# Spreading the four S5 blocks over the dilated stage, two pairs of PSUM banks for the gated unit, and a moved copy of pooled tiles

## The chip, the cores and the metric

The kernel runs on one core of a Trainium2 chip. The metric is the device time of one execution in microseconds. Three runs of the kernel before took 3672.01, 3675.7 and 3679.05 us (median 3675.7).

## The reference, cut to what matters

Two transformer-like blocks run one after the other on a sequence of 1024 tokens with 1024 features. The change lies in the second block, whose input projection feeds four branches:

```python
proj  = rmsnorm_2(x, g) @ w_in             # pool | dilated qkv | stick-breaking qkv | S5
y_pool = pool_mixer(u_pool, pool_w, pool_scale)   # 4 windows: moving mean minus u, times a 128x128 matrix, times a scale
y_dil  = dilated_attention(qkv_dil)               # 3 groups of heads, dilations 1, 4, 16; merged by log-sum-exp
y_sb   = stick_breaking_attention(qkv_sb)
y_s5   = s5_mixer(u_s5, ...)
# s5_mixer: a complex diagonal recurrence h = lam*h + B u over 1024 steps, y = gelu(Re(C h) + d*u),
#           gl = y @ w_glu (512 x 1024);  y = gl[:, :512] * sigmoid(gl[:, 512:])      <- "the gated unit"
merged = sum_b sigmoid(xn @ w_gate[b]) * (y_b @ w_branch[b])
```

S5 is computed in chunks of 8 steps, so the recurrence becomes a matrix product into the state, a scan over 128 chunks and a matrix product out of it. Its 32 groups of channels are done in four blocks m = 0..3 of eight groups.

## The kernel before, in words

Every engine has its own program in order; they meet only through semaphores. There is no planner: the order of each engine's program is written out by hand.

**The projections** (class `Projections`, run by `project_all`). 35 pairs of 128 columns of `w_in` and `w_gate`, t = 0..34. Each pair is seven products i = 0..6 (a fast matrix multiplication with sums and differences of operands), each product 12 matmuls in hi and lo halves, into a PSUM bank taken in a ring of eight: `bank(t, i)` is bank (place of (t, i) + 5) mod 8. ScalarE (ACT) casts weights to their hi half (`cast`, L3163), a cast needing a slot that TensorE (PE) has finished with (ring of seven). It also copies bank (t, 0) away (L3204) and applies the sigmoid of finished gate tiles (L3177). GpSimd (POOL) makes the lo halves. VectorE (DVE) makes the sums and gathers the results.

The pooling of the four windows g is woven in at the pairs t = `POOL_AT[g]` = 20, 23, 26, 29. DVE makes the moving means in pair `POOL_AT[g]`; PE multiplies them by the 128x128 matrix (L3399) in the next pair, `POOL_AT[g]` + 1, right after product 3, into the banks (t, 0) and (t, 1) of that pair, which have been read by then. ACT copies these two banks out with the scale (L3209, counted in `pool_out`). In the kernel before it does so in pair `POOL_AT[g]` + 2, behind that pair's L3204, and so after PE has finished product 0 of that pair. PE's product 1 of that pair reuses the first of the two banks and waits for `pool_out`, product 2 the second.

**The dilated stage** (function `dilated`). 24 blocks of attention j = 0..23 run as a software pipeline over 28 steps, then 11 steps merge the three groups: 39 steps. PE in step j: transposes of values (L3487), scores of block j (L3522, banks 3 and 4), transposes of block j-2 (L3533), outputs of block j-3 (L3548, bank 7). DVE in step j: bias and maximum of block j (L3582 to L3588), a copy of j-2 (L3596), the normalisation of j-3 (L3604, `o_made`). ACT: exponentials of j-1 (L3662), logarithms (L3683) in steps 10, 18 and 26. In the merging steps PE only transposes (L3566). Bank 2 holds the transposed values (`v_taken` counts their copies), banks 0 and 1 are S5's.

**S5** (class `S5Core`) is laid into these steps: on every engine, S5's part of a step comes after the attention's part of the same step. For block m, at step `at_in[m]` PE multiplies into the state (`inputs`, L4320); in the next step DVE multiplies by cosines and sines (`turn`, L4376), and in the one after it adds and scans (`scan`, L4380, L4381, L4387). POOL turns the scan back (`make_state`, L4434, six operations). At step `at_out[m]` PE multiplies out of the state (`outputs`, L4333 and L4336), and in the next step ACT applies the gelu (L4413). POOL's program is one queue: it issues the DMAs that load S5's operands (L4468, L4522, L4523, L4527, L4529), makes the state, stores gelu's result to DRAM (`store`, L4453, eight DMAs) and brings it back in another layout (`back`, L4458), block after block, and then loads the gated unit's weights (L4464).

The gated unit is eight pieces of work i = 0..7 (four column tiles times two halves of the sequence), here called halves. Half i: at step `at_glu[i]` PE makes the value part (L4350), one step later the gate part; then ACT makes the sigmoid of the gate (L4420) and DVE multiplies (L4394). Half 0 waits until all four blocks are back from DRAM (`y_back`). In the kernel before all halves use the banks 0 (value) and 1 (gate), so half i waits until the multiplication of half i-1 is done:

```python
                else:
                    pe.wait_ge(self.glu_done, i)
```

The steps were `at_in` (3, 6, 9, 12), `at_out` (8, 11, 14, 17), `at_glu` (21, 24, 27, 30, 32, 34, 36, 38).

Of the kernel before, what the change touches and what calls it, by code (L numbers as in the profile page):

```python
# [10 lines left out]
ACT = mybir.ActivationFunctionType  # L11
# [8 lines left out]
NB = T // P  # L20
NBA = TA // P
BANK = 512
# [16 lines left out]
class Count:  # L39


    def __init__(self, sem):
        self.sem, self.base = sem, 0
# [2818 lines left out]
Y_POOL, Y_DIL, Y_SB, Y_S5, Y_TILES = 0, 4, 6, 10, 14  # L2862
# [6 lines left out]
S5_L = 8  # L2869
S5_N = T // S5_L  # L2870
# [111 lines left out]
class Projections:  # L2982
# [170 lines left out]
    def scalar(self, act, left_saved):  # L3153
        nc = self.c.nc

        def cast(t, i):
            _, s = self.entry(t, i)
            self.slot_free(act, t, i)
            if i in (0, 1, 6):
                self.wait_raw(act, t, i // 6)  # L3160
            else:
                act.wait_ge(self.s_made, 4 * t + {3: 1, 4: 2, 2: 3, 5: 4}[i])
            nc.scalar.copy(self.w_hi[:, s, :], self.source(t, i)).then_inc(self.hi_made, 1)  # L3163

        def cast_op(n, at):
            for k in range(self.H):
                act.wait_ge(self.op_sum, at + k + 1)
                nc.scalar.copy(self.ops[n][0][:, k], self.sums[n][:, k]).then_inc(self.op_hi, 1)

        def post(t, part):  # L3170
            _, kind, _ = self.pairs[t][part]
            if kind == "plain":
                return
            act.wait_ge(self.u_made, self.N * t + (4, 7)[part])
            view = self.out(t, part)
            if kind == "sigmoid":
                nc.scalar.activation(view, view, ACT.Sigmoid).then_inc(self.posted, 1)  # L3177
            elif kind == "scale":
                nc.scalar.mul(view, view, float(SB_E) ** -0.5).then_inc(self.posted, 1)
            else:  # L3180
                if self.pairs[t - 1][0][1] == "steps":
                    act.wait_ge(self.stored[(t - 1) % 2], self.stored_by[t - 1])
                nc.scalar.copy(self.by_step(part), view.rearrange("p h n -> p (h n)").rearrange("p (k s) -> p s k", s=S5_L)).then_inc(self.posted, 1)

        H = self.H
        cast(0, 0)
        cast(0, 1)
        cast(1, 0)
        cast(1, 1)
        cast(0, 2)  # L3190
        cast_op(5, 0)
        cast_op(3, 2 * H)
        cast(0, 3)
        cast_op(4, 3 * H)
        cast(0, 4)
        act.wait_ge(left_saved, 16)
        for t in range(len(self.pairs)):
            more = t + 1 < len(self.pairs)
            if more and t:
                cast(t + 1, 0)  # L3200
            act.wait_ge(self.used, self.place[t, 0] + 1)
            if t:
                act.wait_ge(self.u_made, self.N * (t - 1) + 2)
            nc.scalar.copy(self.p1[:, :], self.bank(t, 0)).then_inc(self.p1_copied, 1)  # L3204
            if t - 2 in self.POOL_AT:
                g = self.POOL_AT.index(t - 2)
                act.wait_ge(self.pool_mixed, g + 1)
                for n in range(2):
                    nc.scalar.activation(self.pool_sums[1 - self.last_sum[g]][:, n * BANK:(n + 1) * BANK], self.bank(t - 1, n), ACT.Copy,  # L3209
                                         scale=self.pool_scale[:, g:g + 1]).then_inc(self.pool_out, 1)  # L3210
            if t == 0:
                cast_op(6, 5 * H)
                cast(0, 5)
                cast(0, 6)
            if more and t:
                cast(t + 1, 1)
            if t:
                post(t - 1, 1)
            if more:
                for i in (2, 3, 4):  # L3220
                    cast(t + 1, i)
            post(t, 0)
            if more:
                for i in (5, 6):
                    cast(t + 1, i)
        post(len(self.pairs) - 1, 1)

    def vector(self, dve, x_scale):
# [198 lines left out]
def dilated(c, io, proj, skewed, pool_kept, s5, rooms, heads, yT, spare, ident):  # L3427


    nc = c.nc  # L3430
# [20 lines left out]
    def block_tokens(dil, b):  # L3451
# [12 lines left out]
    scored, scores_read, max_made, exp_made, turned, t_dve, t_act, pv, o_made, row_made, done = (  # L3464
        c.sem("dil_" + n) for n in ("scores", "scores_read", "max", "exp", "t", "t_dve", "t_act", "pv", "o", "row", "done"))
# [6 lines left out]
    qk_loaded = [c.sem(f"dil_qk{n}") for n in range(3)]  # L3472
    v_loaded = [c.sem(f"v_in{s}") for s in range(2)]
    v_turned, v_taken, heads_loaded = c.sem("v_turned"), c.sem("v_taken"), c.sem("sb_heads01")
    core = S5Core(c, io, s5, rooms, yT, (3, 6, 9, 12), (8, 11, 14, 17), (21, 24, 27, 30, 32, 34, 36, 38), v_loaded[1])

    def turned_at(step):
        return [(j, step - at) for j, at in enumerate(TURN_AT) if at <= step < at + 2]
# [812 lines left out]
class S5Core:  # L4291


    def __init__(self, c, io, s5, rooms, yT, at_in, at_out, at_glu, after):
        self.c, self.s5, self.rooms, self.yT = c, s5, rooms, yT
        self.at_in, self.at_out, self.at_glu, self.after = at_in, at_out, at_glu, after
        self.glu = io["s5_w_glu_2"][0].rearrange("(k p) n -> p k n", p=P)
        work = yT[:, Y_S5:Y_S5 + 4, :].rearrange("p m t -> p (m t)").rearrange("p (j x) -> p j x", x=BANK)
        self.x, self.gs, self.yy = work[:, 0:4, :], work[:, 4:6, :], work[:, 6, :]
        (self.v_summed, self.x_made, self.x_ready, self.g_ready, self.s_ready, self.summed, self.out, self.y_back, self.glu_summed, self.glu_gated,  # L4300
         self.glu_done, self.zeroed) = (c.sem("s5_" + n) for n in ("v_sum", "x_made", "x_ready", "g", "state_ready", "sum", "out", "y_back", "glu_sum",
                                                                   "glu_gated", "glu_done", "zeroed"))
        self.in_loaded, self.out_loaded, self.y_stored = ([c.sem(f"s5_{n}{m}") for m in range(4)] for n in ("in", "mats", "stored"))
        self.glu_loaded = [c.sem(f"s5_glu_loaded{s}") for s in range(2)]
        self.steps = at_glu[-1] + 5

    def pe(self, pe):
        nc, c, r = self.c.nc, self.c, self.rooms
# [31 lines left out]
        def gate_rows(i, piece):  # L4340
            t, n = divmod(i, 2)
            if piece == 0:
                if i == 0:
                    pe.wait_ge(self.y_back, 16 * 4)
                    pe.wait_ge(self.out, 4)
                else:
                    pe.wait_ge(self.glu_done, i)
                pe.wait_ge(self.glu_loaded[t % 2], 32 * (t // 2 + 1))
            for part, k in [(part, k) for part in range(2) for k in range(4)][4 * piece:4 * piece + 4]:
                last = nc.tensor.matmul(c.ps[:, part, :], r.cs[:, t % 2, part, k, :], r.y_rows[:, k, n * BANK:(n + 1) * BANK], start=(k == 0), stop=(k == 3))  # L4350
            if piece == 1:
                last.then_inc(self.glu_summed, 1)

# [11 lines left out]
    def dve(self, dve):  # L4365
        nc, c, x, gs, decay = self.c.nc, self.c, self.x, self.gs, self.s5["decay"]
        tt = nc.vector.tensor_tensor
# [23 lines left out]
        def multiply(i):  # L4391
            t, n = divmod(i, 2)
            dve.wait_ge(self.glu_gated, i + 1)
            tt(self.yT[:, Y_S5 + t, :].rearrange("p (k s) -> p s k", s=S5_L)[:, 4 * n:4 * n + 4, :], c.ps[:, 0, :].rearrange("p (s k) -> p s k", k=S5_N),  # L4394
               self.rooms.room[:, i % 2, 0:BANK].rearrange("p (s k) -> p s k", k=S5_N), ALU.mult).then_inc(self.glu_done, 1)

        for step in range(self.steps):
# [10 lines left out]
    def act(self, act):  # L4408
        nc, c, chunk, y_dram = self.c.nc, self.c, self.rooms.chunk, self.s5["y"]

        def gelu(m):
            act.wait_ge(self.summed, m + 1)
            nc.scalar.activation(chunk[:, 8 * m:8 * m + 8, :].rearrange("p (i g) k -> p g i k", g=2),  # L4413
                                 c.ps[:, 0:2, :].rearrange("p b (i k) -> p b i k", k=S5_N), ACT.Gelu_apprx_tanh).then_inc(self.out, 1)

        def sigmoid(i):
            act.wait_ge(self.glu_summed, i + 1)
            if i >= 2:
                act.wait_ge(self.glu_done, i - 1)
            nc.scalar.activation(self.rooms.room[:, i % 2, 0:BANK], c.ps[:, 1, :], ACT.Sigmoid).then_inc(self.glu_gated, 1)  # L4420

        for step in range(self.steps):
            for m in range(4):
                if step == self.at_out[m] + 1:
                    gelu(m)
            for i, at in enumerate(self.at_glu):
                if step == at + 2:
                    sigmoid(i)
            yield
# [371 lines left out]
```

## Time and profile before

| | |
|---|---|
| profiled execution | 3676.02 us |
| its span, first to last instruction | 3674.2 us |
| mean granted TensorE clock | 0.951 |
| median of three runs | 3675.7 us |
| PE busy | 3357.6 us (91%) |
| DVE, ACT, POOL busy | 2117.6, 1301.7, 1305.1 us |

The span minus these busy times is idle time of the engine. The projections lie at about 1600 to 2300 us from the span's start, the dilated stage at about 2318 to 2584 us. In listings of an engine in order of time the columns are start, duration, engine, line, operation, tiles, shapes and count; the bracket gives the idle time before it and what ended it.

### The profile page before, as it was taken

The page shows a single profiled execution, that of the slowest core. Times are in us where ns is not written, and L with a number is a line of the kernel's source. Part 1 is how long each engine was busy: PE and PEld are TensorE (multiplying, and loading weights), DVE is VectorE, ACT ScalarE, POOL GpSimd, SP SyncE. Part 2 cuts the span into 40 slices and gives each one's busy share as a digit, 9 for nine tenths or more (in the row PEclk, how much of TensorE's full clock was granted, in tenths as well). Part 3 has the DMA queues.
Part 4 walks back from the last instruction along what each step waited for, and adds up shares of the span by engine and source line. Part 5 has one row for each costly group of instructions (what it writes and reads, how often), then busy time and mean ns, then how long its engine had stood idle before and what let it go on. Part 6 is the DMA issues. An engine that isn't in the chain of part 4 may idle for free. (4 is left out here: it accounts for less than half of the span.)

```text
span 3674.2 us, 43848 instructions
## 1 busy us (share of the span) xinstructions
PE 3357.6 (91%) x16295; PEld 2678.2 (73%) x16295; DVE 2117.6 (58%) x3004; ACT 1301.7 (35%) x2268; POOL 1305.1 (36%) x1052
## 2 busy tenths in 40 slices
PE   5699999989899999959999999778889989999998
PEld 3577777776688888748888777664557767888887
DVE  5346664555876768873333544554455466555586
ACT  3523333143433334422223333242652243222344
POOL 4111212112655520155444544360434235444111
PEclk8799999889999999979999999779999999999999
DMA  8621112133232346223664343642015523233553
GB/s 257 218 61 44 61 46 89 48 109 97 81 111 92 115 155 220 84 68 119 124 126 125 105 136 115 184 144 79 31 55 155 174 83 107 92 113 101 193 185 98
DMA packets 343085, 422.66 MB, mean 115 GB/s; under 512 B 22006, under 2 KB 249794, under 8 KB 341322
## 3 DMA queue, kind: packets, MB, share of 16 engines
q1 hardware_dynamic: 335752, 396.03, 34.6%
q0 software_dynamic: 6400, 16.94, 1.7%
q10 hardware_dynamic: 722, 6.89, 0.5%
q8 instruction: 131, 2.15, 0.2%
q14 instruction: 80, 0.66, 0.1%
HBM read 296.16 MB, written 122.98 MB: 114 GB/s over the span
## 5 line engine op out<-in xcount | busy, mean ns | idle before, releaser
L2350 POOL TENSOR_TENSOR up_w_lo<-up_w_sum,up_w_hi 128x512 fp32r<-128x512 f32 x176 | 247.4, 1434 | 328.5 <-ACT up_w_hi L2326 326.6
L3339 POOL TENSOR_TENSOR px_w_lo<-px_w_sum,px_w_hi 128x512 fp32r<-128x512 f32 x140 | 208.2, 1516 | 292.0 <-ACT px_w_hi L3163 292.0
L2350 POOL TENSOR_TENSOR up_w_lo<-up_raw,up_w_hi 128x512 fp32r<-128x512 f32 x132 | 201.4, 1541 | 128.7 <-ACT up_w_hi L2326 128.7
L1926 ACT CAST down_hi<-down_room 128x1024 fp32r<-128x1024 f32 x154 | 161.0, 1051 | 210.7 <-PE ps L2206 137.7
L1930 DVE TENSOR_TENSOR down_lo<-down_room,down_hi 128x1024 fp32r<-128x1024 f32 x154 | 190.0, 1239 | 73.4 <-ACT down_hi L1926 72.0
L2326 ACT CAST up_w_hi<-up_w_sum 128x512 fp32r<-128x512 f32 x176 | 99.7, 614 | 322.1 <-DVE up_w_sum L2339 322.1
L768 PE MATMUL ps<-h_hi,stream_hi 128*128 128x512 f32 (+1 forms) x488 | 185.3, 380 | 24.6 <-POOL stream_lo L743 17.4
L2556 PE MATMUL ps<-h_hi_at,up_w_lo 128*128 128x512 f32 x704 | 191.3, 394 | 15.7 <-POOL up_w_lo L2350 15.7
L2556 PE MATMUL ps<-h_hi_at,up_w_hi 128*128 128x512 f32 x704 | 192.8, 396 | 7.5 <-ACT up_w_hi L2326 7.5
L2556 PE MATMUL ps<-h_lo_at,up_w_hi 128*128 128x512 f32 x704 | 190.2, 392 | 0.0
L3163 ACT CAST px_w_hi<-px_w_sum 128x512 fp32r<-128x512 f32 x140 | 79.9, 617 | 304.0 <-DVE px_w_sum L3245 303.9
L768 PE MATMUL ps<-h_hi,stream_lo 128*128 128x512 f32 (+1 forms) x488 | 185.1, 379 | 0.0
L768 PE MATMUL ps<-h_lo,stream_hi 128*128 128x512 f32 (+1 forms) x488 | 184.3, 378 | 0.0
L3385 PE MATMUL ps<-xn_hi_at,px_w_hi 128*128 128x512 f32 x560 | 153.2, 396 | 31.6 <-ACT px_w_hi L3163 14.1
L2168 POOL TENSOR_TENSOR down_room<-down_room 128x512 f32<-128x512 f32 x20 | 40.3, 2015 | 391.7 <-ACT down_room L1963 390.6
L2206 PE MATMUL ps<-down_hi 128*128 128x512 f32 x616 | 167.7, 394 | 3.3 <-ACT down_hi L1926 3.3
L3339 POOL TENSOR_TENSOR px_w_lo<-px_raw,px_w_hi 128x512 fp32r<-128x512 f32 x105 | 136.1, 1312 | 87.5 <-ACT px_w_hi L3163 87.5
L2556 PEld LDWEIGHTS ps<-h_hi_at,up_w_lo 128*128 128x128 f32 x704 | 133.5, 190 | 45.3 <-POOL up_w_lo L2350 17.7
L2206 PE MATMUL ps<-down_hi,down_lo 128*128 128x512 f32 x616 | 165.3, 390 | 0.0
L2206 PE MATMUL ps<-down_lo,down_hi 128*128 128x512 f32 x616 | 164.6, 389 | 0.0
L2556 PEld LDWEIGHTS ps<-h_hi_at,up_w_hi 128*128 128x128 f32 x704 | 134.0, 191 | 38.0 <-ACT up_w_hi L2326 9.2
L3385 PE MATMUL ps<-xn_hi_at,px_w_lo 128*128 128x512 f32 x560 | 152.0, 394 | 5.5 <-POOL px_w_lo L3339 5.5
(605 smaller groups left out, 8187.1 us busy)
## 6 DMA issues: line engine op xcount, KB each, us to landing
up_raw<-in_w_up SPq DMA_DIRECT2D x88, 512.0 KB, 4.1
down_room<-hid_kept SPq DMA_DIRECT2D x154, 256.0 KB, 2.8
hid_kept<-up_out SPq DMA_DIRECT2D x44, 512.0 KB, 3.5
down_room<-in_w_down SPq DMA_DIRECT2D x88, 256.0 KB, 4.3
px_raw<-in_w_in SPq DMA_DIRECT2D x38, 512.0 KB, 5.2
proj_kept<-xT SPq DMA_DIRECT2D x34, 512.0 KB, 6.0
px_raw<-in_w_gate SPq DMA_DIRECT2D x32, 512.0 KB, 5.2
gates_kept<-xT SPq DMA_DIRECT2D x32, 512.0 KB, 6.0
```

What stands on the lines that cost most here:

```text
L768: ins = nc.tensor.matmul(ps[:, self.bank + q % 2, 0:size], w[:, i % 2, k * P:(k + 1) * P], r[:, k, at:at + size], start=(x == 0), stop=(x ...
L1926: nc.scalar.copy(hi[:, u % R], both(u)).then_inc(hi_made, 1)
L1930: nc.vector.tensor_tensor(lo[:, u % R], both(u), hi[:, u % R].bitcast(F32), ALU.subtract).then_inc(rest_made, 1)
L2168: step(nc.gpsimd.tensor_tensor(total(half), sq(half, k - 1) if k == (H + 1 if half else 1) else total(half), sq(half, k), ALU.add))
L2206: ins = nc.tensor.matmul(bank(q, j), a[:, u % R, n, j * P:(j + 1) * P], b[:, u % R, 1 - n, :], start=(k == 0 and r == 0), stop=(k == KH - ...
L2326: nc.scalar.copy(w_hi[:, s, :], source(t, i)).then_inc(hi_made, 1)
L2350: nc.gpsimd.tensor_tensor(w_lo[:, s, :], source(t, i), w_hi[:, s, :].bitcast(F32), ALU.subtract).then_inc(lo_made, 1)
L2556: ins = nc.tensor.matmul(bank(t, i), wp[:, s, k * P:(k + 1) * P], op[:, k], start=(r == 0 and k == 0), stop=(r == 2 and k == H - 1))
L3163: nc.scalar.copy(self.w_hi[:, s, :], self.source(t, i)).then_inc(self.hi_made, 1)
L3339: nc.gpsimd.tensor_tensor(self.w_lo[:, s, :], self.source(t, i), self.w_hi[:, s, :].bitcast(F32), ALU.subtract).then_inc(self.lo_made, 1)
L3385: ins = nc.tensor.matmul(self.bank(t, i), wp[:, s, k * P:(k + 1) * P], op[:, k], start=(r == 0 and k == 0), stop=(r == 2 and k == H - 1))
```

## The change

The copies of pooled tiles move from behind L3204 of pair `POOL_AT[g]` + 2 to the end of ACT's part of pair `POOL_AT[g]` + 1. The steps of S5's blocks and of the gated unit's halves get new numbers. The halves from 1 on alternate between the banks (7, 2) and (0, 1), half 0 stays in (0, 1); half 1 waits for the attention's last use of banks 7 and 2, and half i from 2 on waits for the multiplication of half i-2.

```diff
@@ Projections.scalar
-            if t - 2 in self.POOL_AT:
-                g = self.POOL_AT.index(t - 2)
-                act.wait_ge(self.pool_mixed, g + 1)
-                for n in range(2):
-                    nc.scalar.activation(... self.bank(t - 1, n), ACT.Copy, scale=...).then_inc(self.pool_out, 1)
...
             if more:
                 for i in (5, 6):
                     cast(t + 1, i)
+            if t - 1 in self.POOL_AT:
+                g = self.POOL_AT.index(t - 1)
+                act.wait_ge(self.pool_mixed, g + 1)
+                for n in range(2):
+                    nc.scalar.activation(... self.bank(t, n), ACT.Copy, scale=...).then_inc(self.pool_out, 1)
@@ dilated
-    core = S5Core(c, io, s5, rooms, yT, (3, 6, 9, 12), (8, 11, 14, 17), (21, 24, 27, 30, 32, 34, 36, 38), v_loaded[1])
+    core = S5Core(c, io, s5, rooms, yT, (2, 6, 10, 14), (8, 12, 16, 20), (24, 27, 29, 31, 33, 35, 37, 39), v_loaded[1], (o_made, v_taken))
@@ S5Core.__init__
+        self.glu_banks = [(0, 1)] + [((7, 2), (0, 1))[i % 2] for i in range(7)]
@@ S5Core.pe, gate_rows
                 if i == 0:
                     pe.wait_ge(self.y_back, 16 * 4)
                     pe.wait_ge(self.out, 4)
+                elif i == 1:
+                    pe.wait_ge(self.ends[0], 3 * NB)
+                    pe.wait_ge(self.ends[1], 20)
                 else:
-                    pe.wait_ge(self.glu_done, i)
+                    pe.wait_ge(self.glu_done, i - 1)
...
-                last = nc.tensor.matmul(c.ps[:, part, :], ...
+                last = nc.tensor.matmul(c.ps[:, self.glu_banks[i][part], :], ...
```

The sigmoid and the multiplication read the banks of their half in the same way.

## Rows read from the trace of the kernel before

**Rows 1.** Busy time of each engine, 1800 to 1900: PE, PEld, DVE, ACT, POOL, PEclk

```profile
1800.00:1900.00 100.00, 100.00 (x442) 82.81 (x442) 37.19 (x56) 26.40 (x45) 49.46 (x38) 1.00 0.59 124
```

**Rows 2.** Waits of PE, 1615 to 2320: total us, times, longest

```profile
PE ps L3385 <- ACT px_p L3204: 7.3, 4, 1.8
```

**Rows 3.** PE in order of time around the first pooled tile

```profile
2047.75 1.07 PE L3385 MATMUL ps<-xn_hi_at,px_w_lo 128*128 128x512 f32 x4
2050.64 1.16 PE L3385 MATMUL ps<-xn_hi_at,px_w_hi 128*128 128x512 f32 x4 [1.83 <-ACT px_p L3204]
```

**Rows 4.** ACT in order of time, the same stretch

```profile
2046.13 0.62 ACT L3163 CAST px_w_hi<-px_raw 128x512 fp32r<-128x512 f32 x1 [0.30 <-PE ps L3385]
2048.85 0.62 ACT L3163 CAST px_w_hi<-px_raw 128x512 fp32r<-128x512 f32 x1 [2.10 <-PE ps L3385]
...
2049.85 1.27 ACT L3209 ACTIVATE xT<-ps,vec 128x512 f32<-128x512 f32 x2
```

**Rows 5.** PE in order of time, dilated stage, 2315 to 2590

```profile
2333.57 1.12 PE L3533 MATMUL ps<-ident,dil_lg 128*128 128x128 f32 x4
...
2343.68 3.39 PE L4320 MATMUL ps<-s_chunk,s_bm 128*64 128x128 f32 x32 [3.83 <-DMA s_cs<-s_cs_scratch]
...
2374.78 1.19 PE L4333 MATMUL ps<-s_chunk,s_room 128*128 128x128 f32 x4
...
2402.59 0.68 PE L4333 MATMUL ps<-s_chunk,s_room 128*128 128x128 f32 x4 [1.91 <-POOLq L4448]
...
2407.70 0.65 PE L3487 MATMUL ps<-ident,dil_tokens 128*128 128x128 f32 x4
...
2416.96 3.68 PE L4320 MATMUL ps<-s_chunk,s_bm 128*64 128x128 f32 x32 [5.92 <-DMA s_cs<-s_cs_scratch]
...
2456.82 1.20 PE L4333 MATMUL ps<-s_chunk,s_room 128*128 128x128 f32 x4 [8.31 <-issue]
...
2466.03 1.11 PE L3487 MATMUL ps<-ident,dil_tokens 128*128 128x128 f32 x4
...
2491.16 6.49 PE L4350 MATMUL ps<-s_y_rows,s_cs 128*128 128x512 f32 x8 [5.86 <-DMA s_y_rows<-s_y_scratch]
```

**Rows 6.** DVE in order of time, dilated stage

```profile
2352.08 2.47 DVE L4376 TENSOR_TENSOR yT<-ps,s_cs 128x512 f32<-128x512 f32 x4
...
2360.02 2.62 DVE L4387 TENSOR_TENSOR_SCAN yT<-vec,yT 128x128 f32<-128x128 f32 x8
...
2582.44 1.08 DVE L4394 TENSOR_TENSOR yT<-ps,s_room 128x512 f32<-128x512 f32 x1 [7.86 <-ACT s_room L4420]
```

**Rows 7.** POOL in order of time, dilated stage

```profile
2455.41 1.26 POOL L4434 TENSOR_TENSOR s_room<-s_room,yT 128x512 f32<-128x512 f32 x1
2474.20 4.20 POOL L4453 DMA_DIRECT2D s_y_scratch<-s_chunk  x8 [17.53 <-ACT s_chunk L4413]
...
2481.96 0.55 POOL L4458 DMA_DIRECT2D s_y_rows<-s_y_scratch  x1
```

**Rows 8.** ACT in order of time, dilated stage

```profile
2411.62 1.02 ACT L4413 ACTIVATE s_chunk<-ps 128x1024 f32<-128x1024 f32 x1
```

**Rows 9.** Groups of PE's instructions, 2491.1 to 2585: busy, mean ns, idle before

```profile
L4350 PE MATMUL ps<-s_y_rows,s_cs 128*128 128x512 f32 x128 | 62.1, 633 | 15.5 <-DVE yT L4394 9.7 <-DMA s_y_rows<-s_y_scratch 5.9
L3548 PE MATMUL ps<-yT 128*128 128x64 f32 x80 | 11.1, 300 | 0.0
...
L3533 PE MATMUL ps<-ident,dil_lg 128*128 128x128 f32 x16 | 2.7, 327 | 1.3 <-issue 1.3
L3522 PE MATMUL ps<-xT 64*128 64x128 f32 x32 | 2.3, 285 | 0.0
L3533 PE MATMUL ps<-ident,yT 128*128 128x128 f32 x16 | 2.1, 276 | 0.0
```

**Rows 10.** Busy time of each engine, two stretches: PE, PEld, DVE, ACT, POOL, PEclk

```profile
2456.00:2466.00 10.00, 9.18 (x48) 7.44 (x48) 0.00 (x0) 0.00 (x0) 0.67 (x1) 0.50 0.01 4
...
2529.00:2582.00 53.00, 44.56 (x112) 19.56 (x112) 24.29 (x58) 7.17 (x12) 1.49 (x2) 1.00 0.15 54
```

More of the change, by code:

```diff
@@ L3204, in scalar @@
             nc.scalar.copy(self.p1[:, :], self.bank(t, 0)).then_inc(self.p1_copied, 1)
-            if t - 2 in self.POOL_AT:
-                g = self.POOL_AT.index(t - 2)
-                act.wait_ge(self.pool_mixed, g + 1)
-                for n in range(2):
-                    nc.scalar.activation(self.pool_sums[1 - self.last_sum[g]][:, n * BANK:(n + 1) * BANK], self.bank(t - 1, n), ACT.Copy,
-                                         scale=self.pool_scale[:, g:g + 1]).then_inc(self.pool_out, 1)
             if t == 0:
@@ L3225, in scalar @@
                     cast(t + 1, i)
+            if t - 1 in self.POOL_AT:
+                g = self.POOL_AT.index(t - 1)
+                act.wait_ge(self.pool_mixed, g + 1)
+                for n in range(2):
+                    nc.scalar.activation(self.pool_sums[1 - self.last_sum[g]][:, n * BANK:(n + 1) * BANK], self.bank(t, n), ACT.Copy,
+                                         scale=self.pool_scale[:, g:g + 1]).then_inc(self.pool_out, 1)
         post(len(self.pairs) - 1, 1)
@@ L4291, with __init__ @@
 class S5Core:
-    def __init__(self, c, io, s5, rooms, yT, at_in, at_out, at_glu, after):
+    def __init__(self, c, io, s5, rooms, yT, at_in, at_out, at_glu, after, ends):
         self.c, self.s5, self.rooms, self.yT = c, s5, rooms, yT
-        self.at_in, self.at_out, self.at_glu, self.after = at_in, at_out, at_glu, after
+        self.at_in, self.at_out, self.at_glu, self.after, self.ends = at_in, at_out, at_glu, after, ends
         self.glu = io["s5_w_glu_2"][0].rearrange("(k p) n -> p k n", p=P)
@@ L4345, in gate_rows @@
                     pe.wait_ge(self.out, 4)
+                elif i == 1:
+                    pe.wait_ge(self.ends[0], 3 * NB)
+                    pe.wait_ge(self.ends[1], 20)
                 else:
-                    pe.wait_ge(self.glu_done, i)
+                    pe.wait_ge(self.glu_done, i - 1)
                 pe.wait_ge(self.glu_loaded[t % 2], 32 * (t // 2 + 1))
             for part, k in [(part, k) for part in range(2) for k in range(4)][4 * piece:4 * piece + 4]:
-                last = nc.tensor.matmul(c.ps[:, part, :], r.cs[:, t % 2, part, k, :], r.y_rows[:, k, n * BANK:(n + 1) * BANK], start=(k == 0), stop=(k == 3))
+                last = nc.tensor.matmul(c.ps[:, self.glu_banks[i][part], :], r.cs[:, t % 2, part, k, :], r.y_rows[:, k, n * BANK:(n + 1) * BANK], start=(k == 0), stop=(k == 3))
             if piece == 1:
@@ L4393, in multiply @@
             dve.wait_ge(self.glu_gated, i + 1)
-            tt(self.yT[:, Y_S5 + t, :].rearrange("p (k s) -> p s k", s=S5_L)[:, 4 * n:4 * n + 4, :], c.ps[:, 0, :].rearrange("p (s k) -> p s k", k=S5_N),
+            tt(self.yT[:, Y_S5 + t, :].rearrange("p (k s) -> p s k", s=S5_L)[:, 4 * n:4 * n + 4, :], c.ps[:, self.glu_banks[i][0], :].rearrange("p (s k) -> p s k", k=S5_N),
                self.rooms.room[:, i % 2, 0:BANK].rearrange("p (s k) -> p s k", k=S5_N), ALU.mult).then_inc(self.glu_done, 1)
@@ L4419, in sigmoid @@
                 act.wait_ge(self.glu_done, i - 1)
-            nc.scalar.activation(self.rooms.room[:, i % 2, 0:BANK], c.ps[:, 1, :], ACT.Sigmoid).then_inc(self.glu_gated, 1)
+            nc.scalar.activation(self.rooms.room[:, i % 2, 0:BANK], c.ps[:, self.glu_banks[i][1], :], ACT.Sigmoid).then_inc(self.glu_gated, 1)
         for step in range(self.steps):
```

## The prediction

> **What bounds the kernel now.** I read the windows first: where is PE busy all the time, and where not? In the projections it is busy 100 of 100 us at the full clock [rows 1], so there any time that PE waits is time of the kernel. The waits of PE there come next: 7.3 us in four equal waits, named after ACT's copy L3204 [rows 2]. Then the two engines side by side in order of time, for what the named line hides. Around the first pooled tile, PE ends a product at 2048.66 (2047.75 and four matmuls of 0.23) and starts the next at 2050.64 [rows 3]. ACT issues the pooled copies at 2049.85, 1.27 us for two, and PE starts when the first of them is through [rows 4]: the wait is for L3209, behind L3204, not for L3204.
>
> In the dilated stage no engine is full. I read PE in order of time and take each gap with its releaser [rows 5]. PE's program is one queue for attention and S5, so a gap before an S5 product holds up the attention behind it, on every engine. The chain that ends the stage is S5's: load of the operands, product in, scan, state on POOL, product out, gelu, through DRAM and back, then the gated unit. PE reaches the gated unit 5.86 us before the last block is back, and the unit starts at 2491.16 [rows 5]; its last multiplication ends at 2583.52 [rows 6]. So two numbers make the stage: when the unit starts, and the 92.4 us from there to the end.
>
> **Pooled copies.** Moved to the end of the pair before, they follow the cast at 2046.13, which ends at 2046.75; the next cast cannot start before 2048.85, and ACT has 2.10 us free in between [rows 4]. The matrix product that they read stands three of the pair's products earlier on PE, so `pool_mixed` holds nobody. The two copies take 1.27 us and end at about 2048.0, before PE wants the bank at 2048.66. Behind them on ACT stands only that cast, which is not reached. POOL's lo half and the store of the tile (SP) start no later than now. The cover is 0.7 us; if it were gone, the wait would be the copies' overhang, below the present 1.83. Term: -4 x 1.83 = -7.3 us, in a stretch where PE has no other wait to fall into. Bounds: 0 and -7.3.
>
> **When the gated unit starts.** Four effects, in the order of the chain.
>
> (a) Block 0's product in moves from step 3 to step 2. Its operands land at 2343.68 whatever step asks for them, since POOL's DMAs ahead of it are the same. Step 2 ends at 2334.7, so PE now waits 9.0 us in place of 3.83 [rows 5], and step 3 (2334.7 to 2339.85, the start of the wait: 5.2 us) is done after it. Product out 0 stays at step 8, so it comes 5.2 us later.
>
> (b) DVE's share of a block is 2.47 us for the turn and 3.8 us for sums and scan (they end at 2362.6, the scan alone 2.62) [rows 6]. The scan now falls in step 4, ahead of block 5 of the attention, which has two parts (its maxima cover two tiles); until now it stood in step 5, ahead of a block with one part and beside PE's second product in. PE in steps 5 and 6 waits for `scores_read` and for the turned copies behind the turn and the scan. Bounds: 0, if PE's other work covers it, and 6.3, if it covers none; I take 4.0, nearer the upper end, because PE has no S5 product in steps 3 to 5 now. Product out 0 then starts at 2374.78 + 5.2 + 4.0 = about 2384.
>
> (c) From out 0 to out 3 the chain goes through POOL's queue (loads, store, make_state), which has the same list of work. Out 3 waits 8.31 us, put down to "issue": POOL's last make_state ends at 2456.67 [rows 7] and PE starts at 2456.82 [rows 5]. So the chain, not PE, sets this pace, and spacing the steps by four only fills the gaps with attention: 5.92 us before the fourth product in, 8.31 and 1.91 us before out 3 and out 1 [rows 5]. I carry the delay of 9.2 through and take 1 off for a shorter wait of the DMAs. Three of the four products out run at the low clock: out 3 takes 9.2 us (2456.82 to 2466.03), out 1 5.1 us (2402.59 to 2407.70) [rows 5], at granted 0.50 of 2.4 GHz, the 1.2 GHz level [rows 10]. I take the same three; each one more or less is 4.1 us.
>
> (d) Gelu 3 moves from step 18, where the logarithm with its own table load runs ahead of it, to step 21. Until now the store behind it starts 8.2 us after out 3 ended (2466.03 to 2474.20) [rows 5, 7]; gelu 1, without a logarithm, ends at 2412.64, 4.9 us after its product [rows 5, 8]. That is 3 us sooner. From the last store to the unit's start the queue is the same.
>
> Sum: 5.2 + 4.0 - 1 - 3 = +5.2, start at about 2496.4. PE has by then finished step 24's attention (at about 2489) and waits some 7 us, as it waits 5.86 now. Bounds: the three slow products out at the high clock, 3 x 4.1 = -12.3, gives -7; the fourth at the low clock and a second collision like (b), +8.6, gives +14.
>
> **From the start to the end.** Of the 92.4 us, PE spends 62.1 in the unit's matmuls, and these stay [rows 9]. The unit's half 0 now stands at step 24 instead of 21, so attention of three steps moves ahead of it, into the stretch in which S5's chain runs anyway: three of five groups of outputs (11.1 x 3/5 = 6.7), three of four groups of transposes (4.8 x 3/4 = 3.6), all scores (2.3) and the idle 1.3 between them [rows 9]: -13.9 us. The waits for the multiplication, 9.7 us [rows 9], go: half i writes banks that were read a whole half (some 7.2 us) earlier. What is new is half 1's wait for the last output (`o_made`): one DVE operation of 0.42 us after PE's last output, about 0.7 us; nothing is queued behind it on PE but the unit and the short merging transposes. What could be late next is DVE with the merge and the multiplications; it was busy 24.3 of the last 53 us [rows 10], and that work is now spread over about as long, so DVE stays ahead. The weights for halves 4 and 6 are loaded when halves 1 and 3 are done, two halves before their use, as now. Term: -13.9 - 9.7 + 0.7 = -22.9 us. Bounds: -13.2 (the waits stay) and -25 (the first pieces, now 6.49 us where others take 3.6, lose their slow ones in part).
>
> **Sum.** 3676.0 (the profiled execution: span 3674.2 and 1.8 around it; 0.3 above the median) - 7.3 + 5.2 - 22.9 = 3651.0. The next stage starts from the last multiplication and moves with it.
>
> **A rule that speaks against it.** In the trace the single pair of banks costs PE 9.7 us in waits with DVE's multiplication as the releaser [rows 9], and the sum takes them out. The Trainium skill ("TensorE: Matmul & The Clock Gate", section "HAM oscillation — how this bites in real kernels") reports for one thin matmul kernel that adding PSUM double-buffering gave no further gain. By that, the second pair of banks would bring nothing here; the trace disagrees, since its waits name the buffer's reader.
>
> **The rivals.**
> - *Higher clock.* The products out all run at the high clock: 12.3 us sooner, 3639. For it: out 1 did so. Against: three of four did not, and long gaps stand ahead of them. 0.14.
> - *Slipping chain.* DVE and POOL collide in more than one block and the fourth product out is slow too: the start slips by +14 in place of +5, 3660. For it: S5's queue on POOL has little slack. Against: the attention blocks 8 to 15 have one part and leave DVE room. 0.12.
> - *Second banks bring nothing.* The waits stay in another form (sigmoid or multiplication too late by ACT's or DVE's order): -13.2 in place of -22.9, 3661. 0.04.
> - *Pooled copies bring nothing.* Stores or loads set the end of the projections: 3658. Against: PE full there [rows 1]. 0.03.
> - *Slower.* Place: the unit itself. Without its waits, its 16 pieces run at the 1.2 GHz level, as the first does (6.49 us against 3.6): 15 x 2.9 = 43.5 more, 3694. It decides from nine slow pieces on (9 x 2.9 = 26, all that is gained). Against: 1.00 granted from 2529 to 2582, PE busy 44.6 of 53 us [rows 10]; less idle time has nowhere in these rows gone with a lower clock. 0.04.
>
> **How the numbers follow.** The forecast, 3651, has 0.60, with its own range 3644 to 3658; the rivals have 0.37, and 0.03 goes to two of the small ones together, which would end near the time of before. What a measurement of this kernel can tell from no change is 0.2%, 7.4 us. Faster by more, below 3668.3: 0.60 + 0.14 + 0.12 + 0.04 + 0.03 = 0.93; within: 0.03; slower: 0.04. The range for 8 in 10 reaches from the higher clock (3639) to the slipping chain (3660), a little beyond both for the unknown part of (b): 3637 to 3664.
>
> **What would show it.** Pooled copies: no wait of PE before the product that follows them, and L3209 ahead of L3204 in ACT's order. (a): a wait of about 9 us before the first L4320. (b): the first L4333 at about 40 us after that product, not 31 (all times less 7.3 for the earlier stage). (c): no wait before out 3; POOL without large gaps between the second and the last make_state. (d): one L4453 about 5 us after the last product out. The end: no wait of L4350 for L4394, and about 69.5 us from the unit's first matmul to the last multiplication. It would be wrong if the unit started earlier than before (the chain was not bound as I say), if its pieces ran at the low clock, or if waits for L4394 stayed.

## The result and the profile after

The changed kernel takes 3638.49 us (median of 4 runs, 3635.2 to 3643.51), the kernel before in the same comparison 3673.86 us (4 runs, 3670.46 to 3679.05). The ratio is 0.9904, 95% interval 0.9887 to 0.9921: 35 us gone, where 25 were forecast. The time lies inside the range, at its lower edge, and outside the forecast's own 3644 to 3658. The profiled execution after took 3643.51 (span 3641.7) beside 3676.02 (3674.2) before, so the two traces differ by 32.5 us of span, and the table accounts for them. The forecast of 3651.0 was for a profiled execution; of the 12.5 us between it and the median, 7.5 are found in the table, and 5.0 are the distance of the profiled execution, the slowest of the four, from their median.

| | before | after | difference |
|---|---|---|---|
| up to the first copy L3204 of the projections (no changed code) | 1615.5 | 1620.3 | +4.9 |
| projections, first to last L3204 | 679.8 | 669.9 | -9.9 |
| dilated stage, from its first L3487 (t0) to the next stage's first L3830 | 262.8 | 236.8 | -26.0 |
| of these: t0 to the gated unit's first matmul | 166.0 | 166.8 | +0.8 |
| and from there to L3830 | 96.75 | 69.96 | -26.8 |
| rest of the span | | | -1.4 |

The +4.9 lies ahead of everything that was edited, so it belongs to the execution and not to the change. (t0 is 2325.14 before and 2320.20 after. In the experiments times "after t0" are compared, since the starts differ by such amounts.)

**Pooled copies.** PE's waits in the projections after (total us, times, longest), ACT in order of time around the first pooled tile, and PE in the same stretch:

```profile
PE ps L3385 <- POOL px_w_lo L3339: 12.8, 2, 7.4
PE ps L3385 <- DVE xn_lo_at L3250: 9.5, 1, 9.5
```

```profile
2051.06 0.62 ACT L3163 CAST px_w_hi<-px_raw 128x512 fp32r<-128x512 f32 x1 [0.31 <-PE ps L3385]
2051.59 1.26 ACT L3224 ACTIVATE xT<-ps,vec 128x512 f32<-128x512 f32 x2
2053.78 0.62 ACT L3163 CAST px_w_hi<-px_raw 128x512 fp32r<-128x512 f32 x1 [0.94 <-PE ps L3385]
```

```profile
2052.67 1.07 PE L3385 MATMUL ps<-xn_hi_at,px_w_lo 128*128 128x512 f32 x4
2053.58 1.07 PE L3385 MATMUL ps<-xn_hi_at,px_w_hi 128*128 128x512 f32 x4
```

The group with L3204 [rows 2] is no longer in the list (the two groups shown took 13.0 and 9.6 us before). The copies (now L3224) stand behind the cast and still leave ACT 0.94 us before the next one; PE's groups follow each other at 0.91 us where it waited 1.83 [rows 3].

**The dilated stage.** PE in order of time after (start, us, engine, line, operation, count, idle before and its releaser). The edit shifts line numbers: L4320 is now L4321, L4333 is L4334, L4350 is L4354.

```profile
2337.14 3.68 PE L4321 MATMUL ps<-s_chunk,s_bm 128*64 128x128 f32 x32 [7.40 <-DMA s_cs<-s_cs_scratch]
...
2359.60 1.30 PE L3522 MATMUL ps<-xT 64*128 64x128 f32 x8 [2.41 <-DVEq L3585]
...
2379.31 0.68 PE L4334 MATMUL ps<-s_chunk,s_room 128*128 128x128 f32 x4 [0.42 <-DVE yT L4380]
...
2404.38 1.20 PE L4334 MATMUL ps<-s_chunk,s_room 128*128 128x128 f32 x4 [2.89 <-DVE yT L4380]
...
2432.47 1.20 PE L4334 MATMUL ps<-s_chunk,s_room 128*128 128x128 f32 x4 [2.84 <-POOLq L4452]
...
2461.47 1.90 PE L3548 MATMUL ps<-yT 128*128 128x64 f32 x16
2463.20 0.66 PE L4334 MATMUL ps<-s_chunk,s_room 128*128 128x128 f32 x4
...
2468.20 1.06 PE L3522 MATMUL ps<-xT 64*128 64x128 f32 x16
...
2487.02 5.40 PE L4354 MATMUL ps<-s_y_rows,s_cs 128*128 128x512 f32 x8 [1.93 <-DMA s_y_rows<-s_y_scratch]
...
2500.76 10.57 PE L4354 MATMUL ps<-s_y_rows,s_cs 128*128 128x512 f32 x24 [0.52 <-DVE dil_o L3604]
...
2556.98 0.76 PE L3830 MATMUL ps<-heads 128*128 128x128 f32 x2 [6.12 <-DVEq L3947]
```

Before [rows 5], the first product in waited 3.83 us, out 3 waited 8.31 and the unit 5.86. After, the first product in waits 7.40, out 3 does not wait at all, and the unit waits 1.93. Two of the four products out are short here: matmul groups of 0.66 to 0.71 us in out 0 and out 3 (5.0 us for out 3, 2463.20 to 2468.20), of 1.20 in out 1 and out 2 (9.2 us).

The groups of PE's instructions from 2486 to 2552 after (busy us, mean ns, idle before), and windows of out 1, of out 3 and of the unit (columns as in [rows 10], then DMA share and GB/s):

```profile
L4354 PE MATMUL ps<-s_y_rows,s_cs 128*128 128x512 f32 x128 | 58.7, 609 | 2.4 <-DMA s_y_rows<-s_y_scratch 1.9 <-DVE dil_o L3604 0.5
L3548 PE MATMUL ps<-yT 128*128 128x64 f32 x32 | 3.8, 272 | 0.0
...
L3533 PE MATMUL ps<-ident,yT 128*128 128x128 f32 x8 | 1.0, 272 | 0.0
```

```profile
2404.40:2413.60 9.20, 9.20 (x49) 7.41 (x49) 6.93 (x17) 0.00 (x0) 4.66 (x9) 0.50 0.75 219
2463.20:2468.20 5.00, 5.00 (x50) 4.16 (x51) 2.10 (x5) 2.07 (x8) 0.00 (x0) 1.00 0.61 207
2487.00:2500.00 13.00, 12.98 (x56) 7.98 (x56) 1.20 (x3) 4.81 (x6) 0.00 (x0) 0.87 0.00 0
2500.00:2551.00 51.00, 50.35 (x131) 22.69 (x129) 26.70 (x61) 8.02 (x14) 2.99 (x4) 1.00 0.18 62
```

Against [rows 9]: the same 128 matmuls take 58.7 us and not 62.1, the 9.7 us of waits for DVE's multiplication are gone, and of the attention blocks' groups (L3522, L3533, L3548) 4.8 us are left. Out 1 ran at granted 0.50, the 1.2 GHz level, out 3 at 1.00. In the unit the first 13 us have 0.87, and from 2500 on PE is busy 50.35 of 51 us at 1.00.

### The profile page after: what moved, and what is told of

It is laid out like the page before. It is cut to its first block and busy times, and to the rows that moved or that the text cites. A ratio compares the mean times of both kernels' runs of the same rounds, so it can differ in the third digit from the quotient of the medians.

```text
span 3641.7 us, 43847 instructions
## 1 busy us (share of the span) xinstructions
PE 3350.6 (92%) x16295; PEld 2674.9 (73%) x16295; DVE 2120.8 (58%) x3004; ACT 1301.1 (36%) x2267; POOL 1305.2 (36%) x1052
```

## The experiments

Theory A is the prediction's: three gains or losses that add up, namely the pooled copies, the start of the unit, and the stretch from there to the end. Its rivals were that the second pair of banks brings nothing, and that spreading the blocks is what gains, or costs. After the result a further question was open: why the unit started 4 us earlier than forecast. The edits of e2, e3 and e5 to e8 are to the changed kernel, those of e1 and e4 to the kernel before. Each ratio is to the kernel before. A time after t0 comes from the one profiled execution of a kernel.

**e1: the pooled copies alone.** The kernel before with only the first two hunks of the diff (the copies moved to the end of ACT's part of the pair).

> The kernel before with the moved pooled copies alone. Measure: the projections, from the first to the last of ACT's copies L3204: 679.8 us before, 669.9 in the changed kernel; and the dilated stage, from the first L3487 to the next stage's first matmul (L3830): 262.8 and 236.8. Theory: the four waits of 1.83 us go, and with the fourth one the low clock behind it (some 2 us of slower matmuls at 2237 to 2241): projections about 670, stage 262.8, whole time 7 to 10 us less. Rival: PE's time in the projections is given back as another wait (lo halves, stores), projections 677 or more and no gain in the whole.

3663.87 us, ratio 0.9969 [0.9954, 0.9984]. The projections take 669.2 us (before 679.8), the dilated stage 261.6 (262.8). The whole gain of the projections is this edit's, and it is larger than the 7.3 us of waits. Where the rest is, the kernel before shows at its fourth wait, PE in order of time and the clock there, with the same stretch after the change below:

```profile
2233.31 1.07 PE L3385 MATMUL ps<-xn_hi_at,px_w_lo 128*128 128x512 f32 x4
2236.20 1.16 PE L3385 MATMUL ps<-xn_hi_at,px_w_hi 128*128 128x512 f32 x4 [1.83 <-ACT px_p L3204]
2237.20 1.72 PE L3385 MATMUL ps<-xn_lo_at,px_w_hi 128*128 128x512 f32 x4
2238.72 1.91 PE L3385 MATMUL ps<-xn_hi_at,px_w_lo 128*128 128x512 f32 x4
...
2242.46 1.07 PE L3385 MATMUL ps<-xn_hi_at,px_w_lo 128*128 128x512 f32 x4
```

```profile
2215.00:2245.00 30.00, 26.63 (x105) 20.25 (x104) 12.98 (x20) 12.28 (x19) 14.73 (x11) 0.94 0.46 149
```

```profile
2213.00:2243.00 30.00, 28.47 (x121) 22.30 (x120) 14.33 (x21) 12.28 (x19) 14.78 (x11) 1.00 0.47 157
```

After the wait of 1.83 us the granted clock fell for some groups: five groups take 6.26 us (2236.20 to 2242.46) where five that start 0.907 us apart take 4.54, so 1.7 us go behind the wait. After the other three waits the clock stayed (the next group has 1.16 in place of 1.07). 7.3 + 1.7 is 9.0 of 9.9; the last 0.9 is not placed. The expectation came (669.2 for some 670, 10.0 us less in the whole), and the rival, that the time comes back as another wait, falls.

**e2: one pair of banks.**

```diff
-        self.glu_banks = [(0, 1)] + [((7, 2), (0, 1))[i % 2] for i in range(7)]
+        self.glu_banks = [(0, 1)] * 8
                 elif i == 1:
-                    pe.wait_ge(self.ends[0], 3 * NB)
-                    pe.wait_ge(self.ends[1], 20)
+                    pe.wait_ge(self.glu_done, 1)
                 else:
-                    pe.wait_ge(self.glu_done, i - 1)
+                    pe.wait_ge(self.glu_done, i)
```

> The changed kernel with one pair of PSUM banks for all halves of the gated unit, half i waiting for the multiplication of half i-1; steps and pooled copies as changed. Theory: PE waits 1.6 us before each of halves 2 to 7, about 9.7 us in all; the unit's start stays at 166.8 us after the first L3487, the stage takes 246 instead of 236.8. Rival (a second pair of buffers brings nothing, the whole gain of the end part comes from the attention moved ahead): the stage stays at 237 to 238.

3651.39 us, 0.9938 [0.9921, 0.9955]. Up to the unit it is the changed kernel to the tenth of a microsecond (start 166.8 after t0); from there to the next stage it takes 84.16 us in place of 69.96. PE's groups from 2480 to 2568 in e2, and three of its rows in order of time:

```profile
L4353 PE MATMUL ps<-s_y_rows,s_cs 128*128 128x512 f32 x128 | 61.3, 628 | 13.4 <-DVE yT L4397 11.5 <-DMA s_y_rows<-s_y_scratch 1.9
```

```profile
2482.68 5.40 PE L4353 MATMUL ps<-s_y_rows,s_cs 128*128 128x512 f32 x8 [1.89 <-DMA s_y_rows<-s_y_scratch]
...
2497.41 8.83 PE L4353 MATMUL ps<-s_y_rows,s_cs 128*128 128x512 f32 x16 [1.50 <-DVE yT L4397]
...
2544.65 7.13 PE L4353 MATMUL ps<-s_y_rows,s_cs 128*128 128x512 f32 x16 [1.59 <-DVE yT L4397]
```

The second pair is worth 14.2 us: 11.0 of waits (11.5 less the 0.5 that the changed kernel has at its own new wait), 2.6 of slower matmuls (61.3 against 58.7), and 0.6 that is not placed. Of the 2.6, 1.7 lie in one place, behind the wait at 2497.41, where 16 matmuls take 8.83 us; 16 others, behind a wait of 1.59, take 7.13. The stage is 251.0 and not the 246 expected, since PE waits before seven halves and not six, and because of these slower matmuls. The rival falls. The Trainium skill ("TensorE: Matmul & The Clock Gate", section "HAM oscillation — how this bites in real kernels") tells of a thin kernel in which PSUM double-buffering gave no further gain. Here it did gain: in this trace PE itself waited for the reader of the one pair, 11.5 us in all.

**e3: the old steps of the blocks; e4: only the new ones.** e3 puts `(3, 6, 9, 12), (8, 11, 14, 17)` back into the changed kernel; e4 puts `(2, 6, 10, 14), (8, 12, 16, 20)` into the kernel before, with the unit at its old steps and on one pair.

> The changed kernel with S5's four blocks back at their old steps (3, 6, 9, 12 in; 8, 11, 14, 17 out), the unit's halves at the new steps and in two pairs of banks. Theory: what the spreading gives is PE's time, since PE no longer stands in front of S5's products with the attention behind it. With the old steps PE would come to step 24 some 14 us later than it came to step 21 (160 us after the first L3487), so the unit starts at about 174 instead of 166.8 and the stage takes about 244. Rival (S5's chain through POOL and DRAM alone sets the unit's start, as the prediction had it): start at 166 as in the kernel before, stage 236 or less, so that the spreading is worth nothing.

> The kernel before with S5's four blocks at the new steps alone; the unit's halves at the old steps (21, 24, ...), one pair of banks, pooled copies as before. Theory: the unit starts when the last block is back, at 165 to 170 us after the first L3487, with PE waiting there for longer than the 5.9 us of before (some 15 us), and the end part is as before (96.7 us to L3830): stage 262 to 267, no gain. Rival (the spreading shortens S5's chain itself): start at 158 or less, stage 255 or less.

| us after t0 | out 0 | out 3 | unit starts | start to L3830 | stage |
|---|---|---|---|---|---|
| before | 49.6 | 131.7 | 166.0 | 96.75 | 262.8 |
| after | 59.1 | 143.0 | 166.8 | 69.96 | 236.8 |
| e3 | 49.4 | 128.4 | 171.1 | 70.5 | 241.6 |
| e4 | 59.4 | 143.3 | 167.6 | 94.4 | 262.0 |

e3: 3646.3 us, 0.9928 [0.9906, 0.995]. e4: 3677.33 us, 1.0015 [1.0004, 1.0026]. PE's out 3 and its first piece of the unit in e3, and below them the issue of SP's store (L3740) there:

```profile
2441.85 1.19 PE L4334 MATMUL ps<-s_chunk,s_room 128*128 128x128 f32 x4 [8.30 <-issue]
...
2484.52 5.67 PE L4354 MATMUL ps<-s_y_rows,s_cs 128*128 128x512 f32 x8
```

```profile
2463.41 0.32 SPq L3740 DMA_DIRECT2D dil_scratch<-dil_o  x1
```

The same store of SP, the issue of the last way back on POOL's queue and the first piece of the unit in e4:

```profile
2458.45 0.32 SPq L3740 DMA_DIRECT2D dil_scratch<-dil_o  x1
```

```profile
2478.72 0.55 POOL L4458 DMA_DIRECT2D s_y_rows<-s_y_scratch  x1
```

```profile
2484.93 5.72 PE L4350 MATMUL ps<-s_y_rows,s_cs 128*128 128x512 f32 x8 [15.48 <-DMA s_y_rows<-s_y_scratch]
```

In e3 out 3 starts 14.6 us sooner than in the changed kernel, and still the unit starts 4.3 us later: it waits for nothing, because PE comes late. With the blocks close together PE loses 23.5 us in waits ahead of S5's products in and out (the largest again 8.30 before out 3), where the changed kernel loses 13.6. But out 3 ran at the low clock in e3 (groups of 1.19 us) and at the high one in the changed kernel (0.66), and one slow product out is 4.1 us, about as much as the two starts differ by. e5, below, has the new steps of the blocks with out 3 at the low clock, and there PE comes to the unit 2.1 us later than in e3. So it is not shown that the spreading itself gives the 4.8 us of the stage; in whole time, too, e3's interval overlaps the changed kernel's. The start (171.1) and the stage (241.6) lie between what the theory and its rival expected.

In e4 PE loses 13.8 us in such gaps, is at the unit 15.5 us before the last block's rows are back, and gains nothing by it. The stage is 0.8 us shorter, within the 1.1 us by which it differs between the kernel before and e1, whose code is the same there, and the whole is 0.15% slower: no gain, as expected. The chain has not stayed the same, though. Out 0 comes 9.8 us later, one product out less is slow, and the last way back takes 6.2 us from issue to the unit (2478.72 to 2484.93) where it took 9.2 before [rows 5, 7]. SP's store goes out 141.1 us after t0 in e4 and 140.8 in the changed kernel, but 153.3 before and 150.0 in e3: the new steps of the blocks bring it forward. What that is worth is e8's question.

From the kernel before over e4 and e2 to the changed kernel, each step changes one thing in this stage: the steps of the blocks 0.8 us (262.8 to 262.0), the steps of the unit 11.0 (to 251.0), the second pair of banks 14.2 (to 236.8).

**e5, e6, e7: is the chain or PE the bound now?** e5 issues the loads of the unit's first weights before the last store on POOL's queue, so that nothing stands between that store and the last way back. e6 puts block 0's product in back to step 3, `(3, 6, 10, 14)`. e7 does both.

```diff
+            if m == 3:
+                load_glu(0)
+                load_glu(1)
             store(m)
...
-        load_glu(0)
-        load_glu(1)
         back(3)
```

> The changed kernel with the first two loads of the gated unit's weights issued on POOL's queue before the last block's store instead of between that store and the last block's way back (POOL idles there for 13 us). Theory: the last way back is issued when its store has landed, about as now, but its 512 KB no longer share the DMA engines with 1 MB of weights: the 1.9 us that PE waits for it go, the unit starts at about 165 us after the first L3487 (166.8 in the changed kernel), stage 235 (236.8). Rival: the way back is bound by its own latency, start and stage unchanged.

> The changed kernel with block 0's product in at step 3 instead of 2; all else as changed. It tests steps (a) and (b) of the prediction: the wait of PE for the operands falls from 7.4 to some 3.5 us because step 3 of the attention fits into it, and turn and scan stand where they stood in the kernel before. Theory: the first product out starts at about 50 us after the first L3487 (59.1 in the changed kernel, 49.6 before), and most of these 9 us reach the unit's start, through POOL's queue and through PE's arrival: start at 158 to 162, stage 228 to 232 (236.8). Rival: the later steps are spaced for PE and swallow it; start 165 or later, stage unchanged.

> The two edits together: block 0's product in at step 3, the unit's weights loaded before the last store. Theory: the gains add, since one is in front of the last store and one behind it: start at 156 to 161 us after the first L3487, stage 226 to 231 (236.8 in the changed kernel), whole time some 6 to 10 us below the changed kernel. Rival: PE's arrival at step 24 is the bound (164.9 in the changed kernel) and only one of them counts: as the better of the two alone.

| us after t0 | out 0 | out 3, start to end | unit starts | stage | time, ratio |
|---|---|---|---|---|---|
| after | 59.1 | 143.0 to 148.0 | 166.8 | 236.8 | 3638.49, 0.9904 [0.9887, 0.9921] |
| e5 | 60.2 | 145.6 to 154.7 | 173.2 | 243.5 | 3639.26, 0.9903 [0.9878, 0.9929] |
| e6 | 50.0 | 139.4 to 144.4 | 164.0 | 234.3 | 3638.71, 0.9902 [0.9871, 0.9933] |
| e7 | 49.2 | 140.1 to 149.2 | 168.1 | 237.9 | 3638.66, 0.9896 [0.9867, 0.9925] |

None is told apart from the changed kernel in time. PE's rows of e5 (out 3, the unit) and of e6 (products out 0 and 3, the unit):

```profile
2459.45 1.17 PE L4334 MATMUL ps<-s_chunk,s_room 128*128 128x128 f32 x4
...
2487.00 5.76 PE L4354 MATMUL ps<-s_y_rows,s_cs 128*128 128x512 f32 x8
```

```profile
2365.33 1.17 PE L4334 MATMUL ps<-s_chunk,s_room 128*128 128x128 f32 x4
...
2454.65 0.66 PE L4334 MATMUL ps<-s_chunk,s_room 128*128 128x128 f32 x4
...
2479.32 5.71 PE L4354 MATMUL ps<-s_y_rows,s_cs 128*128 128x512 f32 x8 [0.32 <-DMA s_y_rows<-s_y_scratch]
```

e5's profile does not answer its question: out 3 fell on the low clock (groups of 1.17), and PE, not the rows, was late (no wait at the unit). The way back is issued 6.5 us after the store began in place of 7.8, since POOL now waits 1.50 us for the store to land. e6 brings out 0 the 9.1 us sooner that (a) and (b) of the prediction had cost, but out 0 is then at the low clock too (1.17 against 0.68), and 3.6 us of the lead are left at out 3. The unit starts 2.8 us sooner and waits only 0.32 us, since PE arrives only 1.2 us sooner (163.7 against 164.9): hardly more is to be had. The chain and PE meet at the unit within 2 us in the changed kernel. All three expectations were missed: e5's and e7's stages are longer than the changed kernel's (6.7 and 1.1 us), and e6's is 2.5 us shorter where 5 to 9 were expected.

Which product out meets the low clock differs between kernels whose edit lies elsewhere. With the old steps of the blocks three of four are slow, but not the same three (out 0, 2 and 3 before, out 1, 2 and 3 in e1, whose code is the same in this stage, and in e3). With the new ones out 1 and 2 are slow in the changed kernel, e2, e4 and e8, three products out in e5 and in e6, all four in e7. What decides it stays open.

**e8: the second group's rows late again.** In the changed kernel SP issues the store of the second group of the attention's outputs (L3740) and its load-back (L3715), 1 MB each, well ahead of the last way back; before the change they ran beside it. SP's rows after, and before:

```profile
2461.02 0.32 SPq L3740 DMA_DIRECT2D dil_scratch<-dil_o  x1
2464.94 0.37 SPq L3715 DMA_DIRECT2D dil_others<-dil_scratch  x1
```

```profile
2478.39 0.32 SPq L3740 DMA_DIRECT2D dil_scratch<-dil_o  x1
2484.44 0.37 SPq L3715 DMA_DIRECT2D dil_others<-dil_scratch  x1
```

POOL's rows after, from the last make_state to the issue of the last way back:

```profile
2459.21 1.28 POOL L4438 TENSOR_TENSOR s_room<-s_room,yT 128x512 f32<-128x512 f32 x1
2473.53 4.20 POOL L4457 DMA_DIRECT2D s_y_scratch<-s_chunk  x8 [13.05 <-ACT s_chunk L4417]
...
2481.29 0.55 POOL L4462 DMA_DIRECT2D s_y_rows<-s_y_scratch  x1
```

From the issue of the last way back to the unit's first matmul it is 5.7 us after (2481.29 to 2487.02) and 9.2 before (2481.96 to 2491.16 [rows 5, 7]). e8 holds SP back with one more wait:

```diff
         sp.wait_ge(done, 2)
+        sp.wait_ge(pv, 20)
```

> The changed kernel with one wait more on SP: the store of the second group's rows to DRAM (1 MB, and their load back, 1 MB) waits for outputs 0 to 19, so that it starts some 15 us later, at about the time of the last block's way back, as it did in the kernel before. Theory: in the kernel before the last way back took 9.2 us from issue to landing because these 2 MB ran beside it, in the changed kernel 5.7; with the collision put back it takes 8 to 9 and the unit starts 2 to 3 us later, at about 169.5 after the first L3487, stage 239. Rival: the landing depends on the weights' load alone, nothing changes (start 166.8).

3644.43 us, 0.9918 [0.9897, 0.9938], an interval that overlaps the changed kernel's: the loss is read from the trace. The unit starts 171.8 after t0, 5.0 later than in the changed kernel; the stage takes 241.9, 5.1 more. SP, POOL and PE in e8:

```profile
2465.39 0.32 SPq L3741 DMA_DIRECT2D dil_scratch<-dil_o  x1
```

```profile
2472.72 0.55 POOL L4463 DMA_DIRECT2D s_y_rows<-s_y_scratch  x1 [2.21 <-DMA s_y_scratch<-s_chunk]
```

```profile
2480.53 5.52 PE L4355 MATMUL ps<-s_y_rows,s_cs 128*128 128x512 f32 x8 [6.21 <-DMA s_y_rows<-s_y_scratch]
```

POOL now waits 2.21 us for its own store, which runs beside SP's megabyte, and the way back takes 7.8 us from issue. With out 3 ending 0.7 later in this execution that is 0.7 + 2.2 + 2.1 = 5.0. It is more than the 2 to 3 us expected, because the store is held up too. So the transfers of SP's queue, not S5's own work, had set part of the unit's start.

## Why the prediction was right or wrong

**Pooled copies, -7.3: right in mechanism, -9.9 measured.** The wait was for L3209 behind the named L3204 and is gone with the move. The mis-sized part is the matmuls behind the fourth wait, 1.7 us, which I did not look at.

**(a) and (b), +9.2: right in mechanism, helped by an early landing.** Out 0 starts 59.1 after t0 and 49.6 before, +9.5. From product in 0 to out 0 it is 42.2 us where it was 31.1, so the two effects cost 11.1; the operands landed 1.6 us sooner (16.9 after t0, before 18.5), which also makes PE's wait 7.40 and not 9. The collision on DVE is there (2.41 us before the scores at 2359.60, and smaller ones): PE's waits between the two products are 5.9 us and were 1.9, the 4.0 that (b) took. Step 3 of the attention, which now stands there, takes 4.8 ((a) had 5.2); the other 2.3 of the 11.1 are not placed.

**(c), -1: wrong in two ways that cancel in part.** I took three products out at the low clock as before. Out 0 and out 3 met the high clock, so only two were slow: -4.1. The reason given, long gaps ahead of the slow ones, does not fit the rows: the slow out 0 has no wait ahead of it and the fast out 1 has 1.91 [rows 5]. And I read out 3 as waiting for the chain alone. After the change it does not wait; POOL's last make_state ends at 2460.49 and PE, busy with attention until then, starts out 3 at 2463.20, 2.7 us later, where before it started 0.15 later [rows 5, 7]. That and smaller shifts give +1.7. PE's own time before the unit therefore counts as much as the chain's: in e3, e5 and e7, where out 3 is slow, PE is the last to come.

**(d), -3: right.** From out 3's end to the last store it is 5.3 us (2468.20 to 2473.53), before 8.2.

**From the last store to the unit, "the queue is the same": wrong, -3.5.** The queue is the same, and the last way back is issued 7.8 us after the store as before. What I missed are transfers of another queue, SP's. The new steps of the blocks put more attention ahead of out 3, and with it these transfers, which then run ahead of the way back and not beside it. e4, which has these steps alone, shows it too (6.2 us in place of 9.2), and e8 puts the transfers back and loses 5 us.

So the start: 9.5 - 4.1 + 1.7 - 2.8 - 3.5 = +0.8, as measured; the forecast was +5.2. This is the term that was most wrong.

**From the start to the end, -22.9: right in mechanism, -26.8 measured.** The last multiplication ends 65.6 us after the unit's first matmul, as this row of DVE shows (2551.53 + 1.07 - 2487.02); the forecast was 69.5.

```profile
2551.53 1.07 DVE L4398 TENSOR_TENSOR yT<-ps,s_room 128x512 f32<-128x512 f32 x1 [5.73 <-ACT s_room L4424]
```

Attention moved ahead: of L3548 7.3, of L3533 3.8, scores 2.3, idle 1.3, together 14.7 (forecast 13.9). The waits: 9.7 less the new 0.5. The term that was mis-sized is the matmuls, "these stay": they fell by 3.4 to 58.7. Of this, 1.1 is the first piece (6.49 before, 5.40 after), and 1.2 is one piece of the kernel before, which takes 4.86 where others take 3.65:

```profile
2514.86 4.86 PE L4350 MATMUL ps<-s_y_rows,s_cs 128*128 128x512 f32 x8
```

It stands behind attention groups with an idle of 1.29 us [rows 9], not behind a wait for the multiplication, and these groups moved ahead. With the 14.7 and 9.2 the sum is 27.3, 0.5 more than measured, which is not placed.

**The rivals.** "Higher clock" named 3639, the time that came, but by another way, and that is luck: two of the four products out still run at the low clock. "Slipping chain", "second banks bring nothing" (e2) and "pooled copies bring nothing" (e1) did not happen. Nor did the slower one: only the first piece of the unit is slow (5.40), and from 2500 to 2551 the granted clock is 1.00.

## What to carry to other kernels

- A wait of an in-order engine is priced by its length and by the instructions behind it: compare the durations of the groups right after the wait with undisturbed ones, and add the difference to the wait (2.6 us on 11.0 here, 1.7 on 7.3).
- Where attention or other filler moves ahead of a critical transfer, list the DMAs that the filler triggers on every queue: whether they run beside or ahead of that transfer was worth as much as any edit of the chain itself.
- An edit that frees an engine's time can be worth nothing alone (e4). Before reading what it is worth together with others from two traces, compare the clock of the same groups in both: one product out at the other clock is 4.1 us, as much as the spreading seemed to give in e3.

## What was not expected of the hardware

- Short waits of PE are followed by a low granted clock in some places and not in others. Of four equal waits of 1.83 us in the projections one was (0.94 over 30 us, groups of 1.72 and 1.91 in place of 1.07), although PE was busy for the same 9.4 of the 11.2 us up to the end of each wait. In e2 a wait of 1.50 us was, while one of 1.59 was not, nor was one of 1.50 in the kernel before (16 matmuls of 7.13 us again). What PE did before does not tell these apart in the rows read here.
- The same way back of S5's last block took 5.7 us (changed kernel), 6.2 (e4) and 6.6 (e6) from issue to use where SP's two transfers of 1 MB had been issued 16 us and more before it, and 7.8 (e8) and 9.2 us (before) beside them.
